# Low-rank products, key norm and splits of the RWKV-7 layer in another order, from its norm to its first chunk

## The diff under test

In `mix_and_project`, the low-rank products use linearity: (xn + xx * mu) @ w is xn @ w plus xx @ (mu * w). The three weights lie side by side as 256 columns (`low[0]`), DVE makes a second copy scaled by `mu` (`low_mu`), and PE multiplies `xn` by the one and `xx` by the other, in four matrix instructions per chunk each. The first set comes before the projections, the second inside the first unit of the first projection, which is now K. The order is K, R, V. `dense` can go through a unit chunk by chunk with both tiles at once (`both`); in the last unit of K and of R it signals each chunk that it is done with (`used`), and ACT and DVE put the next projection's split in its place. All of a projection's mixed inputs are computed ahead, into R's or V's own buffer. ACT makes `k * k_k` and its squares during R, PE sums them between R and V, and DVE takes the reciprocal and ACT the root during V. The three low-rank weights, the two of `rates` and one small matrix are loaded at the block's start, in seven transfers.

In `rates`, PE does the two first low-rank products, spreads the key factors with low-rank products between them, and then does the products of `A`. ACT makes the factor of `k`, DVE multiplies by it. The two fills are on POOL, and the first decays and exponentials of the scan are made here too. In `chunks`, two transfers are left, and they land in a buffer that the low-rank products are done with. The factor -exp(-0.5) of the decays is applied chunk by chunk. The semaphores of layer 0 are cleared behind it by one more instruction on POOL and used again.

Cut to its core, the diff is:

```diff
 def dense(...):
+    def products(m, k): ...   # the six matrix instructions of tile m, chunk k, as before
+    if u in both:
+        for k in range(nk):
+            chunk_ready(k)
+            for m in range(2):
+                mm = products(m, k)
+                if k == nk - 1:
+                    mm.then_inc(tile_done, 1)
+                elif m and u == used[0]:
+                    mm.then_inc(used[1], 1)
+        continue
 ...
 mix_and_project, PE:
-for j in range(3):                       # low rank, after each mixed chunk
-    for k in range(KC):
-        pe.wait_ge(mixed, j * KC + k + 1)
-        ... P[0:n, 2 * j + hf, 0:HT], w[k], xf[:, k % 2, ...]
+for k in range(KC):
+    pe.wait_ge(xn_ready, e * KC + k + 1)
+    low_products(k, low[0], xn, k == 0, False)
+dense(pe, firsts[0], units[0:4], ws, xm, chunk_ready=first_chunk,   # low_products(c, low_mu, xx, ...)
+      before={firsts[0] + 2: lambda: pe.wait_ge(low_free, 3)},
+      both=(units[0], units[3]), used=(units[3], chunk_used))
+dense(pe, firsts[1], units[4:8], ws, xm, ..., both=(units[4], units[7]), used=(units[7], chunk_used))
+key_sums()
+dense(pe, firsts[2], units[8:12], ws, xm, ..., before={firsts[2] + 1: lambda: pe.wait_ge(kk_read, 1)})
 mix_and_project, ACT:
-for k in range(KC):
-    act.wait_ge(mixed, (3 + j) * KC + k + 1)
-    if k == 0 and j:
-        act.wait_ge(tile_done, firsts[j])
-    split_head(act, xf[:, k % 2, :], xm[0][:, k, :])
+for u in range(4):
+    if u == 3 and j < 2:
+        heads(j + 1)         # chunk k waits for chunk_used, the last for tile_done
+    ... two tiles copied out, weight_head(act, unit0[j] + u + 2, units, ws)
+    if j == 1 and u in (1, 2):
+        for m in range(4 * u - 4, 4 * u):
+            keys(m)
 mix_and_project, DVE:
+dve.wait_ge(stage_in, landed)
+for mu, at in ((1, slice(0, 64)), (4, slice(64, 128)), (5, slice(128, 256))):
+    dve.tensor_tensor(low_mu[:, :, at], low[0][:, :, at], vec[...].to_broadcast(...), ALU.mult)
 norm_dve(dve, step, i, xn, V_MIX + KC)
 ...
 rates, PE:
-for n in range(2 * KC):
-    ... low product n, and head_sums every second n
-head_sums(KC - 1)
-pe.wait_ge(kk_inv, 1)
-for m in range(KC): ... from_rows product m
+low_product(0)
+low_product(1)
+for m in range(KC):
+    key_factors(m)
+    if m + 2 < KC:
+        low_product(m + 2)
+for n in range(KC, 2 * KC):
+    low_product(n)
 rates, POOL:
-pool.tensor_tensor(N_[:, m, :], K[:, m, :], ...)
+pool.memset(start["S"][:, :, :], 0.0); pool.memset(start["Y"][:, :, :, :, :], 0.0)
     pool.wait_ge(kb_read, m + 1)
+    pool.wait_ge(s_made, m + 1)
     pool.tensor_tensor(A[:, m, :], A[:, m, :], N_[:, m, :], ALU.mult)
 rates, DVE:
+for m in range(KC): key_by_factor(m)     # N_ times the spread factor, from PSUM
+decays(dve, step, 0, L, start)
+for m in range(KC): key_by_scale(m)      # K times s, waits s_made
 ...
+nc.clear_and_free_semaphores(layer0_sems)
```

More of the change, by code:

```diff
@@ L1687, in mix_and_project @@
+                units = range(U_R, U_WO)
+                low_bank = 4 - firsts[0] // 2 % 2 * 4
+                sum_bank = firsts[2] // 2 % 2 * 4 + 2
                 i, e = state["norm"], state["early"]
@@ L1724, in _, with low_products @@
[L1724 to L1727, removed]
+                        def low_products(k, w, x, first, last):
+                            for m in range(2):
+                                for hf in range(2):
+                                    mm = pe.matmul(P[:, low_bank + 2 * m + hf, 0:HT], w[:, k, m * 128:(m + 1) * 128],
+                                                   x[:, k, hf * HT:(hf + 1) * HT], start=first, stop=last)
+                            if last:
+                                mm.then_inc(low_done, 1)
@@ L1729, in _ @@
+                        key_sums()
+                        dense(pe, firsts[2], list(units[8:12]), ws, xm,
+                              chunk_ready=lambda k: pe.wait_ge(xsplit_ready, x0 + 2 * KC + k + 1),
+                              before={firsts[2] + 1: lambda: pe.wait_ge(kk_read, 1)})
                     @block.scalar
                     def _(act):
-                        units = range(U_R, U_WO)
-                        norm_act(act, i, e, xn, None, units, ws)
[L1733 to L1736, removed]
@@ new lines, in _ @@
+                        norm_act(act, i, e, xn, None, units, ws)
+                        heads(0)
+                        act.wait_ge(low_done, 1)
+                        for rows, dst, b, f in ((slice(0, 64), twa, 0, ACT.Tanh), (slice(64, 128), twa, 0, ACT.Copy),
+                                                (slice(0, 128), tg, 2, ACT.Sigmoid)):
+                            act.activation(halves(dst[rows, :]), P[rows, low_bank + b:low_bank + b + 2, 0:HT], f)\
+                               .then_inc(low_free, 1)
@@ new lines, in _ @@
+                        for k in range(KC):
+                            if k + 1 < KC:
+                                difference(k + 1)
+                            mix(0, k)
+                            if k:
+                                rest(0, k - 1)
+                        rest(0, KC - 1)
+                        dve.wait_ge(low_done, 1)
+                        for k in range(KC):
+                            mix(1, k)
+                        for k in range(KC):
+                            rest(1, k)
@@ new lines, in _ @@
+                        for k in range(KC):
+                            dve.wait_ge(xsplit_ready, x0 + KC + k + 1)
+                            mix(2, k)
+                        for k in range(KC):
+                            rest(2, k)
+                        dve.wait_ge(kk_summed, 1)
+                        dve.tensor_scalar(halves(inv), P[0:HROWS, sum_bank:sum_bank + 2, 0:HT], 1e-24, None, ALU.max)\
+                           .then_inc(kk_read, 1)
+                        dve.wait_ge(kk_read, 1)
```

370 lines of the change are left out of this document (214 added, 156 removed).

## The computation

```python
xx = concatenate([prev, xf[:, :-1]]) - xf            # xf = rms_norm(h)
xr, xw, xk, xv, xa, xg = [xf + xx * mu[j] for j in range(6)]
r, k, v = xr @ wr, xk @ wk, xv @ wv                  # 1024 x 1024 each
w_log = -softplus(-(w0 + tanh(xw @ w1) @ w2)) - 0.5  # w1: 1024 x 64
decay = exp(-exp(w_log))
a = sigmoid(a0 + (xa @ a1) @ a2)                     # a1: 1024 x 64
g = sigmoid(xg @ g1) @ g2                            # g1: 1024 x 128
kk = hs(k * k_k)                                     # hs: 16 heads of 64
kk = kk / maximum(sqrt(sum(kk * kk, axis=-1)), 1e-12)
k = k * (1.0 + (a - 1.0) * k_a)
o, s_fin = wkv7_scan(s_init, hs(r), hs(decay), hs(k), hs(v), kk, hs(a))
```

## Baseline

| | us |
|---|---|
| median of 3 runs (2186.61 to 2192.37) | 2191.14 |
| the profiled execution | 2192.04 |
| its span in the trace | 2190.2 |
| PE busy in the span | 1953.3 (89%) |
| DVE busy | 865.6 (40%) |
| ACT busy | 644.8 (29%) |
| POOL busy | 708.6 (32%) |

### Its profile

The page is one execution under the profiler, slowest core; times in us unless marked ns, Lnnn a source line. Parts: engine busy times, 40 slices in busy tenths (PEclk is TensorE's granted clock), DMA queues, the critical chain, the costliest instruction groups (busy, mean ns, idle before and its releaser), DMA issues. The chain is left out here.

```text
span 2190.2 us, 50130 instructions
## 1 busy us (share of the span) xinstructions
PE 1953.3 (89%) x22715; PEld 1783.5 (81%) x22715; DVE 865.6 (40%) x1193; ACT 644.8 (29%) x1019; POOL 708.6 (32%) x320
## 2 busy tenths in 40 slices
PE   6997796999999999996888869999655999999998
PEld 5995574669999999993887649999323999999998
DVE  2004347755420242427122145654589542024242
ACT  3221344664331332231222212222001433133221
POOL 2410003553344344321222123333532344434432
PEclk9996897999999999997888659999877999999999
DMA  7203961242442222221110000000210232222210
GB/s 214 69 1 112 334 212 59 89 165 97 154 183 98 96 97 95 79 78 38 58 59 20 14 11 4 4 4 4 102 48 0 97 106 88 87 97 96 88 69 40
DMA packets 51870, 184.37 MB, mean 84 GB/s; under 512 B 15238, under 2 KB 25378, under 8 KB 37450
## 3 DMA queue, kind: packets, MB, share of 16 engines
q1 hardware_dynamic: 51658, 181.16, 24.2%
HBM read 173.28 MB, written 16.25 MB: 87 GB/s over the span
## 5 line engine op out<-in xcount | busy, mean ns | idle before, releaser
L293 POOL TENSOR_TENSOR ws_t<-ring,ws_t 128x2048 fp32r<-128x2048 f32 x80 | 368.3, 4603 | 597.0 <-ACT ws_t L266 597.0
L249 PE MATMUL P<-hidh,ws_t 128*128 128x260 f32 x2688 | 436.0, 284 | 10.3 <-DVE hidl L306 10.3
L249 PE MATMUL P<-uh,ws_t 128*128 128x260 f32 x2560 | 417.4, 284 | 6.2 <-DVE ul L362 6.2
L249 PEld LDWEIGHTS P<-hidh,ws_t 128*128 128x128 f32 x2688 | 371.8, 190 | 11.1 <-issue 11.1
L249 PEld LDWEIGHTS P<-uh,ws_t 128*128 128x128 f32 x2560 | 354.7, 190 | 7.3 <-DVE ul L362 6.8
L249 PE MATMUL P<-hidl,ws_t 128*128 128x260 f32 x1344 | 271.7, 284 | 0.0
L249 PE MATMUL P<-ul,ws_t 128*128 128x260 f32 x1280 | 258.5, 284 | 0.0
L266 ACT ACTIVATE ws_t<-ring 128x2048 fp32r<-128x2048 f32 x80 | 152.8, 1910 | 286.4 <-PE P L249 286.4
L249 PEld LDWEIGHTS P<-hidl,ws_t 128*128 128x128 f32 x1344 | 208.0, 189 | 0.0
L249 PEld LDWEIGHTS P<-ul,ws_t 128*128 128x128 f32 x1280 | 197.7, 189 | 0.0
L249 PE MATMUL P<-xmh,ws_mix 128*128 128x260 f32 x768 | 144.1, 308 | 26.5 <-DVE xml L306 26.5
(11 more groups left out here) (347 smaller groups left out, 2999.5 us busy)
## 6 DMA issues: line engine op xcount, KB each, us to landing
ring<-in_weights SPq DMA_DIRECT2D x104, 1024.0 KB, 4.9
ring<-in_rows SPq DMA_DIRECT2D x32, 384.0 KB, 4.5
raw<-in_rows SPq DMA_DIRECT2D x32, 384.0 KB, 4.8
ring<-in_cv_slc SPq DMA_DIRECT2D x64, 128.0 KB, 2.2
full<-in_win_k SPq DMA_DIRECT2D x8, 512.0 KB, 4.0
ring<-in_win_v SPq DMA_DIRECT2D x8, 512.0 KB, 4.2
out_win_k<-in_win_k SPq DMA_DIRECT2D x8, 512.0 KB, 5.9
out_win_v<-in_win_v SPq DMA_DIRECT2D x8, 512.0 KB, 6.6
```

The costliest lines, as they stand in the source:

```text
L249: mm = pe.matmul(P[:, n // 2 % 2 * 4 + 2 * m + hf, 0:HT], w, xs[:, i * nk + k, hf * HT:(hf + 1) * HT], start=first_k and w is wh and xs is xh,
L293: pool.tensor_tensor(ws[:, u % 2, 1, :], ring[:, u % RING, :], ws[:, u % 2, 0, :].bitcast(F32), ALU.subtract).then_inc(wsplit_ready, 1)
```

## Forecast, written ahead of the run

PE was taken as the bound, losing time to cold, starved projection starts, half clock in the rates and idleness before the chunks. Gains 40.6 + 22.7 + 10.7 = 74.0 off 2192.04, less 1 for gaps: 2119 us, range 2105 to 2138.

## Measured

Faster: a run takes 3.4% less time than it did.

The changed kernel takes 2116.57 us (median of 4 runs, 2116.01 to 2120.7), the kernel before, on the same chip, 2190.63 (4 runs, 2186.61 to 2192.37): a ratio of 0.9663, interval 0.9643 to 0.9684. The forecast was 2119 in 2105 to 2138. The profiled execution of after spans 2114.7 us, 75.5 less than before's.

The account below looks back on a forecast made before the run.

Parts of the forecast that it names:

- Norm: Norm before the projections: three DVE multiplies, waiting for transfers and POOL's split, make `xn` start 7.9 us late.
- The landing at 989: Before the norm: all seven transfers, some 1.7 MB, that the three DVE multiplies wait for land near 989 us.
- Low-rank and K: Products on `xn` run to 1019.0; K's first unit holds 14.6 us of `xx` products and 2.0 of waiting.
- Handovers: K to R and R to V: no gap, no cold start; V ends at 1179.8, gain 40.6 us including the norm's loss.
- Rival C: Handovers starve: R's or V's chunks come late and the clock falls; two cost 17 us, about 2136; chance 0.15.
- Rates: Rates after V, PE at clock 0.50: 47.5 us instead of 70.2, gain 22.7 us.
- The loop of 8 spreadings and 6 products: PE's loop in the rates: 25.1 us less 1 for the warm start; first factor at 31.7 us.
- 8 x 1.97 = 15.8: End of the rates: eight pairs of DVE and POOL products, durations added because they exclude each other, 15.8 us.
- Rival A: Rates stay warm as PE comes warm from V: rates 34.5 us, another 13 off, 2106; chance 0.1.
- Rivals B and D: B: norm only 2.6 to 4 us late, 2114, chance 0.12. D: projections stay at clock 0.50, slower than before, 0.03.
- Into the chunks: Between rates and PE's first chunk product: 3.3 us instead of 14.0, gain 10.7 us.
- Sum: Whole kernel: gains of 40.6, 22.7 and 10.7 make 74.0 us, less 1 for gaps: 2119 us.

Follow-up runs that it names:

- experiment 1: The changed kernel with the three multiplies of low_mu moved on DVE from ahead of the norm to right behind it: 2109.19 us.
- Experiment 2: The changed kernel with the chunk-by-chunk handover undone from K to R and from R to V, early mixes kept: 2119.16 us.
- experiment 6: The changed kernel with 14 of the 16 key sums on PE left out, all waits kept: 2111.88 us.
- experiment 7: The changed kernel with the rates' PE instructions reordered: two low-rank products, all eight spreadings, then the other 14 low-rank products: 2110.81 us.
- Experiment 8: The changed kernel with all 48 PE instructions of the rates on 128 rows, weights and spreading matrix padded with zero rows: 2099.70 us.
- experiment 9: The changed kernel with the rates' 32 low-rank instructions on zero-padded 128 rows and the 16 spreadings on 20 rows: 2103.62 us.

## Looking back

### Why the prediction was right

**Norm.** Forecast 7.9 us late, by a blocked first multiply; measured 7.5, with DVE and POOL as drawn. The landing at 989, which is 985.5 in after's time, came 1 us early: the multiply started at 984.50. POOL held it all the same, and experiment 1 takes the loss away.

**Low-rank and K.** PE's products on `xn` took 16.7 us (17.4), those on `xx` at most 8 x 1.92 = 15.4 (14.6); the wait for the three activations was 2.01 by the view of waits (2.0).

**Handovers.** The result, no gap and clock 1.00, was right; the reason was given in the wrong place. The prediction counted on chunks freed in K's last unit for the start, and on the key sums as cover for V. Experiment 2 prices all of the first at 2.9 us and experiment 6 the second at zero. What the change removed of the 19.2 us that the old handover lost is the order on ACT that let POOL's split in ahead of the first rest (9.9), the mix ahead of each head (3.4 more, 13.3 together), and, argued and not shown alone, 6 us by two tiles a chunk in the first unit. This was measured from K to R; from R to V it was not undone. Rival C was priced accordingly too high: its chance stood on a mechanism that, undone, costs 3 us and not 17.

**Rates.** 48.8 against 47.5, two misses of opposite sign. "The loop of 8 spreadings and 6 products takes 25.1, less 1 for the warm start", 24.1, took 27.2, because a change between 20-row and 64-row weights costs about 0.3 us (experiment 7) and the sum had no term for it: the first factor came at 34.9 us and not at 31.7. "8 x 1.97 = 15.8" was 8 x 1.73 = 13.9: PE's pace of 1.73 ruled up to the last pair, and a pair on the shared port is no longer than that. The port does exclude, but the price is less than the sum of the two instructions. That the two misses nearly cancel, 3.2 late and 1.9 early, is luck.

**Rival A**, warm rates, did not come: full PE at 0.50. Experiment 8 shows where the trace and the rule of the Trainium skill (TensorE: Matmul & The Clock Gate, Part 1) part: with the same number of instructions and columns on 128 rows the clock is 1.00, as the rule has it, and with 64 and 20 rows it is not. The same page (Why this matters for your kernels) says a product on 32 rows takes as long as one on 128; here an instruction on 64 rows took 0.86 us or more in experiment 7 and one on 128 rows 0.44 in experiment 8 (two of them every 0.88 us), since the clock was another: the measurement decides. At one clock the trace agrees with the page: the first four instructions of the rates took 1.99 us at 1.00 on 64 rows in after and on 128 in experiment 8.

**Rivals B and D** did not come either: the norm was 7.5 us late, and PE's clock was 1.00 from 1004 to V's end.

**Into the chunks.** 10.8 against 10.7. **Sum**: 72.7 us between the outer marks for the 73 forecast; the rest of the 75.5 is the 3.5 of a start of the stage that moves from run to run, less 0.8 behind.

### What to carry to other kernels

When PE stands still at the start of a stage, look at what each chunk must pass through on DVE and ACT and at what POOL does to the SBUF port then; here the order on ACT was worth 9.9 us a handover, making the inputs early 3.4 to 7, and handing over finer 2.9 for two. Look at the granted clock wherever PE is full: products that fill few rows, padded with zeros, ran here at twice the clock with the same number of PE instructions (two fills on POOL and room for the padded weights are the price). Put nothing that waits for a transfer ahead of a short chain that others wait for.

### What the runs showed of the hardware

- Of 48 float32 products on 64 and 20 rows the first few, behind V, ran at clock 1.00 and all others at 0.50, with PE busy 24.00 of 24.00 us; zero-padded to 128 rows they ran at 1.00. With two thirds of them padded the clock was 1.00 but for one fall to a mean of 0.66 over 5 us.
- A change between weights of 20 and of 64 rows cost 0.29 to 0.32 us at clock 0.50. In experiment 9 a turn of four (20 and 128 rows) had a pitch of 2.15 us, against 1.75 all on 128 rows: 0.2 a change at 1.00.
- A DVE product of 0.70 and a POOL product of 1.28, both reading two SBUF operands and released together, take 1.70 to 1.73 as a pair; DVE alone does both in 1.22.
